# A mixture-of-experts stage whose slots are split by token tile: 32 slots per expert and tile in place of 64 per expert

## The diff under test

`CAP` becomes 32 and the slots are counted per token tile: an expert's 64 columns are 32 for the first tile of tokens and 32 for the second. If a tile has more than 32 tokens for an expert, there is a second pass. The gather of a tile's slots uses that tile's tokens only, for four experts (two pairs) in one matmul of 128 columns. The slots of a pair lie as 64 rows of the first tile and 64 of the second, so that a scatter matmul uses 64 rows for each tile's bank. `sel` of a pair is one 128x128 matrix, transposed once. Down uses four column tiles of 32. `sel` and `xg` are made once for two pairs; the routing weights of the slots are picked by VectorE in place of ScalarE.

```diff
-CAP = 64
+CAP = 32
+ROWS = TT * CAP
...
-        xg = [mid[:, D * i:D * i + D].rearrange("p (t n) -> p t n", t=KT) for i in range(2)]
-        sel = mid[:, 4 * D:4 * D + D // 2].bitcast(BF16).rearrange("p (t e s) -> p t e s", t=TT, e=OCT)
+        xg = [mid[:, 2 * D * i:2 * D * i + 2 * D].rearrange("p (t n) -> p t n", t=KT) for i in range(2)]
+        sel = mid[:, 4 * D:4 * D + D // 4].bitcast(BF16).rearrange("p (q t e s) -> p q t e s", q=OCT // 2, t=TT, e=2)
...
         hT = small[:, 512:768]
-        selT = [small[:, 768 + 128 * i:896 + 128 * i].bitcast(BF16) for i in range(2)]
+        selT = [small[:, 768 + 64 * i:832 + 64 * i].bitcast(BF16) for i in range(2)]
+        strip_junk = small[:, 896:896 + 2 * TT]
...
         HB, GB, YB = ps[4], ps[5], ps[6:8]
-        HB16 = HB[:, FF:FF + P].bitcast(BF16)
+        HB16 = HB[:, FF:FF + P // 2].bitcast(BF16)
+        HBW = HB[:, FF + P // 2:FF + P // 2 + 2 * TT]
+        strips = cst[:, C_STRIP:C_END]
 
...
+        def xg_rows(b, t):
+            return xg[b][:, t, :].rearrange("p (e t s) -> p t e s", t=TT, s=CAP)
+
+        def slot_rows(bank, a):
+            return bank[:, 2 * a * P:2 * a * P + 2 * P].rearrange("p (t e s) -> p t e s", t=TT, s=CAP)
+
...
-                free(mm(ps[7][:, NE:2 * NE], ones, emask[:, 0, :], True, False))
+                free(mm(ps[7][:, NE:2 * NE], tri_strict, emask[:, 1, :]))
                 assert not freed
-                mm(ps[7][:, NE:2 * NE], tri_strict, emask[:, 1, :], False, True)
-                mm(ps[7][:, 2 * NE:3 * NE], ones, emask[:, 0, :], True, False)
-                mm(ps[7][:, 2 * NE:3 * NE], ones, emask[:, 1, :], False, True).then_inc(rank_ready, 1)
+                mm(ps[7][:, 2 * NE:4 * NE], ones, emask[:, :, :]).then_inc(rank_ready, 1)
 
...
                     if half == 0:
                         pe.wait_ge(sts_ready, pairs + 1)
                         pe.wait_ge(y2_ready, pairs + 1)
-                    for tt in range(TT):
-                        for i in range(3):
-                            mm(ACC[tt * 2 + half][:, :], selT[q % 2][:, tt * P:tt * P + P],
-                               yp[:, i, half * 512:half * 512 + 512], False, False, skip_group_check=True)
-
-                def gather(gathers, q, half, bank=GB):
-
-                    if half == 0:
-                        pe.wait_ge(sel_ready, gathers + l + 1)
-                    elif bank is GB:
-                        pe.wait_ge(xg_act, gathers + 1)
-                    for t in range(4 * half, 4 * half + 4):
-                        for i in range(3):
-                            for tt in range(TT):
-                                m = mm(bank[:, t % 4 * P:t % 4 * P + P], xp[:, i, tt, t:D:KT], sel[:, tt, 2 * q:2 * q + 2, :],
-                                       i == 0 and tt == 0, i == 2 and tt == TT - 1)
+                    for i in range(3):
+                        for tt in range(TT):
+                            rows = slice(ROWS * tt, ROWS * tt + ROWS)
+                            mm(ACC[tt * 2 + half][:, :], selT[q % 2][rows, :], yp[rows, i, half * 512:half * 512 + 512],
+                               False, False, skip_group_check=True)
+
+                def gather(bank, ts, b):
+
+                    for a, t in enumerate(ts):
+                        for tt in range(TT):
+                            for i in range(3):
+                                m = mm(bank[:, 2 * a * P + tt * P:2 * a * P + tt * P + P], xp[:, i, tt, t:D:KT],
+                                       sel[:, 2 * b:2 * b + 2, tt, :, :], i == 0, i == 2)
                                 if freed:
                                     free(m)
-                    m.then_inc((gth0_ready, gth1_ready)[half], 1)
-
-                gather(base * ROUNDS * 4 + l, 0, 0)
-                gather(base * ROUNDS * 4 + l, 0, 1, HB)
-                pe.wait_ge(xg_dve, base * ROUNDS * 4 + l + 1)
+                    return m
+
+                first = base * ROUNDS * 4
+                pe.wait_ge(sel_ready, first + 4 * l + 2)
+                for f, bank in enumerate((GB, YB[0], HB, YB[1])):
+                    gather(bank, (2 * f, 2 * f + 1), 0).then_inc((gth0_ready, gth1_ready)[f % 2], 1)
+                pe.wait_ge(xg_act, first + 2 * l + 2)
+                pe.wait_ge(xg_dve, first + 2 * l + 2)
                 apart(pe)
                 with pe.Fori(base * ROUNDS, end * ROUNDS) as rnd:
                     for q in range(OCT // 2):
...
                         for slot in gu:
                             pe.wait_ge(ring_full[slot], (expert_gen(slot, q, l, rnd) + 1) * 16)
                         pe.wait_ge(sts_ready, n + 1)
-                        pe.wait_ge(xg_act, n + l + 1)
+                        pe.wait_ge(xg_act, n + 2 * l + 2)
+                        pe.wait_ge(xg_dve, n + 2 * l + 2)
                         for t in range(KT):
-                            if t == 4:
-                                pe.wait_ge(xg_dve, n + l + 1)
                             for e in range(2):
-                                m = mm(HB[64 * e:64 * e + 64, :], xg[q % 2][:, t, e * CAP:e * CAP + CAP],
+                                at = q % 2 * P + e * ROWS
+                                m = mm(HB[64 * e:64 * e + 64, :], xg[q // 2][:, t, at:at + ROWS],
                                        gu_view(gu[2 * e])[:, :, t, :], t == 0, t == KT - 1, tile_position=(0, 64 * e))
                                 if freed:
                                     free(m)
                         m.then_inc(gu_ready, 1)
                         freed.extend(gu)
-                        gather(n + l + 1, (q + 1) % 4, 0)
+                        if q % 2 == 0:
+                            pe.wait_ge(sel_ready, n + 4 * l + 4)
+                        fills = [(t, t + 1) for t in (q % 2 * 4, q % 2 * 4 + 2)]
+                        gather(GB, fills[0], 1 - q // 2).then_inc(gth0_ready, 1)
                         scatter(n, q + 3, 0)
                         pe.wait_ge(h_ready, n + 1)
                         for ft in range(2):
                             nc.tensor.transpose(HB[:, ft * P:ft * P + P], hb[:, ft:FF:2], ident)
-                        for tt in range(TT):
-                            nc.tensor.transpose(HB16[:, tt * P:tt * P + P], sel[:, tt, 2 * q:2 * q + 2, :], identb[:, :])
+                        nc.tensor.transpose(HB16[:, :], sel[:, q, :, :, :], identb[:, :])
 
                         own = (rnd % ROUNDS) * OCT + 2 * q
                         for i in range(3):
-                            for tt in range(TT):
-                                m = mm(HB[:, FF + P:FF + P + 2], sel[:, tt, 2 * q:2 * q + 2, :], wp[:, i, tt, bass.ds(own, 2)],
-                                       i == 0 and tt == 0, i == 2 and tt == TT - 1)
+                            m = mm(HBW, sel[:, q, :, :, :], wp[:, i, :, bass.ds(own, 2)], i == 0, i == 2)
                         m.then_inc(ht_ready, 1)
                         scatter(n, q + 3, 1)
-                        gather(n + l + 1, (q + 1) % 4, 1)
+                        pe.wait_ge(xg_act, n + 2 * l + 3)
+                        gather(GB, fills[1], 1 - q // 2).then_inc(gth1_ready, 1)
                         for slot in down:
                             pe.wait_ge(ring_full[slot], (expert_gen(slot, q, l, rnd) + 1) * 16)
                         pe.wait_ge(hts_ready, n + 1)
                         for half in range(2):
                             for ft in range(2):
-                                for e in range(2):
-                                    m = mm(YB[half][64 * e:64 * e + 64, :], hT[:, ft * P + e * CAP:ft * P + e * CAP + CAP],
-                                           down_view(down[e])[:, ft, half * 512:half * 512 + 512], ft == 0, ft == 1,
-                                           tile_position=(0, 64 * e))
-                                    if half and ft and e == 0:
-                                        m.then_inc(ring_free[down[0]], 1)
+                                for tt in range(TT):
+                                    for e in range(2):
+                                        strip, at = CAP * (2 * tt + e), ft * P + e * ROWS + tt * CAP
+                                        m = mm(YB[half][strip:strip + CAP, :], hT[:, at:at + CAP],
+                                               down_view(down[e])[:, ft, half * 512:half * 512 + 512], ft == 0, ft == 1,
+                                               tile_position=(0, strip))
+                                        if half and ft and tt and e == 0:
+                                            m.then_inc(ring_free[down[0]], 1)
                             m.then_inc(yb_ready, 1)
...
-                def gathered(gathers, b):
+                def gathered(gathers, bank, ts, b):
 
                     act.wait_ge(gth0_ready, gathers + 1)
-                    for t in range(4):
```

(82 more changed lines are left out.)

## The program it belongs to

```python
def swiglu(h, w_gate, w_up, w_down):
    return (jax.nn.silu(h @ w_gate) * (h @ w_up)) @ w_down
...
    for l in range(DEPTH):                                    # DEPTH = 2
        ...
        u = (x * (1.0 + sc2) + sh2).reshape(B * S, D)         # 256 x 1024
        y = moe(u, ...)         # top 8 of 64 experts per token, each swiglu 1024 -> 256 -> 1024,
                                # weighted sum, plus one shared swiglu
        x = layer_norm(DN_ALPHA * x + (1.0 + g2) * y, ln_g[l, 1], ln_b[l, 1])
```

## Where the time went without the edit

| | us |
|---|---|
| median of 3 runs (lowest, highest) | 1814.35 (1807.78, 1814.42) |
| span of the profiled execution | 1806.3 |
| PE busy (share of the span) | 1727.2 (96%) |
| PEld busy | 971.9 (54%) |
| DVE busy | 558.0 (31%) |
| ACT busy | 466.5 (26%) |
| PE's share of the chain that ended last | 93% |
| DMA read over the span | 533.39 MB, mean 296 GB/s |

### Profiler output for the unedited kernel

One profiled execution on the slowest core, in us unless ns is written; L12 is line 12 of the kernel. 1 busy time (PEld: TensorE's weight loads), 2 busy tenths in 40 slices (PEclk: granted clock), 3 DMA queues, 4 the chain that ended last, 5 costly groups with the idle time before them and its releaser, 6 DMA issues.

```text
span 1806.3 us, 28175 instructions
## 1 busy us (share of the span) xinstructions
PE 1727.2 (96%) x10622; PEld 971.9 (54%) x10688; DVE 558.0 (31%) x1254; ACT 466.5 (26%) x1037; POOL 45.3 (3%) x49
## 2 busy tenths in 40 slices
PE   5999999999999999999979999998999999999995
PEld 3476775745445544544535777665445445544542
DVE  0013333423333233333232133234333333333335
ACT  2012230222323323233220222121323323223232
POOL 2000000200000000000010000011000000000000
PEclk8999899899999999999989999999999999999998
DMA  9834563779999999999773258364999999999990
GB/s 341 317 117 152 222 233 128 308 280 381 371 379 378 371 380 371 377 370 376 283 253 140 94 186 318 120 271 194 374 380 375 374 372 383 371 373 378 376 362 24
DMA packets 116104, 535.22 MB, mean 296 GB/s; under 512 B 8928, under 2 KB 8976, under 8 KB 66128
## 3 DMA queue, kind: packets, MB, share of 16 engines
q1 hardware_dynamic: 114096, 529.54, 75.9%
q0 software_dynamic: 1952, 4.93, 0.9%
HBM read 533.39 MB, written 1.05 MB: 296 GB/s over the span
## 4 chain that ended last, share of the span: by engine, by line
PE 93%; DVE 3%; issue 1%; DMA 1%; ACT 1%; SPq 1%; DVEq 0%; PEldq 0%; ACTq 0%
PE ps L498 91%; DMA cst<-in_constants 1%; PE ps L866 1%; PE ps L693 1%; SPq L381 1%; DVE mid L1268 0%; PE ps L868 0%; PE ps L566 0%; DVE wide L1190 0%; ACT mid L913 0%; DVE wide L1178 0%; ACT wide L913 0%; PE ps L893 0%; DVE wide L1176 0%; DVE bst L1180 0%
## 5 line engine op out<-in xcount | busy, mean ns | idle before, releaser
L498 PE MATMUL ps<-ring,mid 128*64 128x512 f32 (+1 forms) x2208 | 524.1, 596 | 8.5 <-DVE mid L1293 4.7
L498 PEld LDWEIGHTS ps<-ring,mid 128*64 128x64 f32 (+1 forms) x2208 | 176.7, 141 | 333.5 <-issue 331.8
L498 PEld LDWEIGHTS ps<-mid,wide 128*128 128x128 bf16 x3168 | 211.8, 147 | 71.5 <-issue 51.9
L498 PE MATMUL ps<-ring,small 128*64 128x512 f32 x1024 | 233.8, 598 | 0.0
L498 PE MATMUL ps<-mid,wide 128*128 128x128 bf16 x3168 | 220.4, 226 | 5.7 <-DVE mid L1284 5.7
L498 PE MATMUL ps<-uT,ring 128*128 128x256 f32 (+1 forms) x1024 | 214.9, 369 | 0.5 <-ACT wide L913 0.5
L498 PEld LDWEIGHTS ps<-uT,ring 128*128 128x128 f32 x1024 | 181.2, 200 | 29.3 <-issue 8.1
L498 PE MATMUL ps<-wide,small 128*128 128x512 bf16 x726 | 178.4, 378 | 6.9 <-ACT wide L913 3.1
L913 ACT ACTIVATE wide<-ps,wslot 128x512 bf16<-128x512 f32 x128 | 87.9, 687 | 290.5 <-PE ps L498 290.5
L913 ACT ACTIVATE small<-ps 128x256 f32<-128x256 f32 (+2 forms) x160 | 64.8, 405 | 355.4 <-PE ps L498 293.9
L1320 DVE SCALAR_TENSOR_TENSOR wide<-ps,wslot,wide 128x512 f32<-128x512 f32 x128 | 96.1, 750 | 142.3 <-ACT wide L913 142.3
(11 more groups left out here) (144 smaller groups left out, 956.3 us busy)
## 6 DMA issues: line engine op xcount, KB each, us to landing
ring<-in_w_exp_gate SPq DMA_DIRECT2D x128, 1024.0 KB, 8.7
ring<-in_w_exp_up SPq DMA_DIRECT2D x128, 1024.0 KB, 10.7
ring<-in_w_exp_down SPq DMA_DIRECT2D x128, 1024.0 KB, 8.2
ring<-in_w_ada SPq DMA_DIRECT2D x56, 1024.0 KB, 8.0
ring<-in_w_in SPq DMA_DIRECT2D x40, 1024.0 KB, 13.8
ring<-in_w_o SPq DMA_DIRECT2D x8, 1024.0 KB, 13.2
ring<-in_w_br_fox SPq DMA_DIRECT2D x4, 1024.0 KB, 14.9
ring<-in_w_br_dil SPq DMA_DIRECT2D x4, 1024.0 KB, 6.7
```

Source lines behind the costliest of these rows:

```text
L498: return nc.tensor.matmul(dst, lhsT, rhs, start=start, stop=stop, **kw)
```

## Timing with the edit

The edit saved 7.5% of the run time.

The changed kernel took 1675.43 us (median of 4 runs, 1673.48 to 1679.12) against 1811.07 us (median of 4 runs) for the kernel before: ratio 0.9249, 95% interval 0.9225 to 0.9273, about 135 us less. The forecast was 1690 us in a range of 1662 to 1735.

What follows compares the result with a forecast made beforehand. TensorE's pace was to give way to weight loads, 15.05 us a pair. At 15.2 us a pair, a layer takes 469 us against 533, saving 127 us in all less 3: 1690 us, range 1662 to 1735.

Steps and rivals of the forecast that it cites:

- The limit moves to the loads: Expert stages: the path moves from TensorE to weight loads, 6.29 MB a pair at 418 GB/s, 15.05 us.
- TensorE waits in each pair: Expert stages: TensorE's need falls to about 13.6 us a pair, so it waits for gate/up of each pair.
- All three savings: TensorE's work per pair: gather 1.7 us less, scatter about 1.25 us less, a few small matmuls 0.15 us less.
- The small steps: A few small matmuls in each pair, taken from TensorE's work: 0.15 us.
- Row halves overlap: Scatter: matmuls on two row halves overlap, halving its 2.5 us; if not, TensorE needs 14.8 us, end nearly the same.
- Down on four column tiles costs the same: Down in each pair: twice the matmuls, but four column tiles run together, so still 3.5 us.
- The sum of a layer: Expert stage per layer: 7.1 + 452 + about 6 makes 465, taken as 469 us, against 533; gain 64.
- The other two terms: Layer sum: 7.1 us until ring slots come free, and 30 pairs of loads at 15.05 us, 452 us.
- The 3 us for a longer first select and gather: First select and gather get longer: 3 us taken off the 127 us gain.
- The other side: A tile has over 32 tokens for one expert: another 32-pair pass, about 480 us, total about 2,170; slower 0.07.

## Review

### Why the time fell by 135 us, and what the prediction had right and wrong

**The main cause.** TensorE set the pace of the expert stages and got less to do: a pair of experts went from 16.64 to 14.42 us. With half of the down weights left unloaded (a sixth of the traffic), the old kernel's layer-1 stage took 542.75 us, unchanged from 542.8: there the loads cost nothing and TensorE's work alone set the time. 1.33 us a pair come from the gather, whose matmuls went from 48 to 24; doing each of them twice in the new kernel brought 92 us back (1767.5 against 1675.4 us). 1.09 us come from the scatter, whose matmuls on the two row halves of the array overlap; with both put on one half, a half scatter took 1.39 in place of 0.75 us and layer 1's stage 509.6 in place of 476.0 us. The other steps of a pair take back 0.20 us. With the pairs at which the loop turns, the mean saving is 2.26 us, 145 us over 64 pairs; about 6 us a layer of it are lost again, as TensorE then waits for loads.

**The limit moves to the loads: right, but only for the last part of each stage.** The prediction set a floor of 6.29 MB a pair at 418 GB/s, 15.05 us. The loads ran at 422 GB/s, 14.91 us. With a third of the gather left out of the changed kernel TensorE's need fell by another 0.49 us a pair and the kernel took 1676.6 against 1675.4 us: nothing was gained, and TensorE's waits for weights went from 8.0 to 37.6 us.
The Trainium skill, "HBM Reference", section "Specifications (TRN2)", puts a core that streams alone at about 425 GB/s. The 422 GB/s of this trace agree.

**TensorE waits in each pair: wrong.** The prediction gave TensorE a need of 13.6 us a pair, 1.4 us under the floor. It is 14.42 us, and 14.49 with the loop's turns, 0.4 us under it. All three savings were put too high. The gather gave 1.33 us for the 1.7 forecast: the 1.69 us that was halved lasts to the end of the last matmul, which overlaps the next step, where from start to start a half gather took 1.53 and 1.58 us. The scatter gave 1.09 us for 1.25 (2.59 us before, 1.50 after). The small steps, put at 0.15 us less, took with gate/up and down 0.20 us more. From start to start, half of both would have been 2.85 us, and 2.42 were gained. The records put 0.35 of the missing 0.43 us at four places in a pair where 128-row and 64-row matmuls now follow each other: each of these passages takes 0.07 to 0.09 us more than before (from the last scatter matmul to the next step's start, 0.31 in place of 0.22 us). With the scatter on one row half they show the same 0.31 us.

With so small a difference, the two pairs that lie ready in the ring when the stage begins lasted for 20 of the 32 pairs. Up to there TensorE ran without a wait; only then did pairs go at the loads' 14.9 us. With a third of the gather left out, and so 0.9 us a pair under the floor, the first wait came after 10 pairs, which agrees. The 31 intervals from first to last gate/up of layer 1 came to 520.95 us before and 456.56 after. With half of the down weights left unloaded, and 1.7 us added for the faster first gate/up, they came to 450.95 us, so waits for loads cost 5.6 us. TensorE's idle time that the trace puts down to these loads, 4.5 us in layer 1, is part of that.

**Row halves overlap: right, and the forecast that it hardly matters was wrong.** The prediction said that without overlap TensorE would need 14.8 us and the end be nearly the same. With all scatter matmuls on one row half a pair took 15.70 us, above the floor, and the stage 34 us longer.
The Trainium skill, "TensorE: Matmul & The Clock Gate", "Part 3: Packing small matmuls — row/col tiling", says that most of the array sits idle under a matmul of fewer than 128 rows, and that several such matmuls can run in it at the same time. The pair of measurements, 0.75 us on two row halves and 1.39 us on one, agrees.

**Down on four column tiles costs the same: right within 0.1 us.** Down took 3.57 us against 3.48 us before, for twice as many matmuls.

**The sum of a layer: close by errors that cancel.** The forecast was 533 us now and 469 after. Measured: 542.8 and 476.0. Both forecasts left out the ends of the stage. Before the change the last pair took 21.8 us and the first 18.4, not 16.7. After it, the last down weights landed at 823.7 us and the stage ended at 838.5: 14.8 us, where the sum had 6. The last gate/up had waited for its own weights until 819.08 us, and a whole pair of TensorE's work and the last scatter, 19.4 us, came behind it. The other two terms were near: 9.2 us from the stage's start to the first load's issue, where 7.1 had been put until a slot comes free, and 452 us from there to the last landing, where 30 pairs of loads had been put at 456. The gain, 64 us forecast, was 67. The 3 us for a longer first select and gather were near: the stretch between the two stages grew by 2.6 us, from 337.9 to 340.5.

**The other side, a second pass, did not happen, and its price was sized about right.** The prediction named a second pass over all experts, at 480 us, as the strongest way to a slower kernel. 128 gate loads show that 32 slots held every tile's tokens. When altered data did force a second pass in the new kernel with half its down loads, it took 2132 us, about 470 us above the 1662 expected of it without one. That pass went at TensorE's pace of 14.42 us a pair, where the forecast had the loads' 15.05.

### What to carry to other kernels

A busy share of 96% with loads at 372 GB/s was two limits 11% apart (16.7 and 14.9 us a pair). Before costing a cut to the first, work out the second from its undisturbed rate in short windows (418 GB/s here, not the mean of 372), and stop cutting where they meet: here another half microsecond a pair bought nothing. And when an experiment alters data in a kernel whose work depends on the data, read the part ahead of the alteration, by stage, not the total.

### What was not expected of the hardware

- The order of matmuls on separate row halves did not matter. Issued as three on one half and then three on the other, six took 0.76 us, the same as taking turns (0.75 us). Matmuls on one half start 0.215 us apart, so had the fourth started only after the third had, about 1.1 us would have been needed. What lets the second group start so early stays open: the records show starts in twos, 0.01 us apart, but don't tell the banks or row halves apart.
  The Trainium skill, in "TensorE: Matmul & The Clock Gate", "Part 3: Packing small matmuls — row/col tiling", has matmuls start and end strictly in program order. The 0.76 us doesn't fit that with this spacing, and the measurement decides.
- Six 64-row matmuls on one and the same half took 1.39 us, no less than six 128-row matmuls before the change (1.29 and 1.30 us). Both start 0.215 us apart; the extra 0.1 us lies between the last of them and the next step, where 64-row matmuls give way to 128-row ones.
- Passing between 128-row and 64-row matmuls took 0.07 to 0.09 us more than passing between the same steps with 128 rows throughout, four times a pair: 0.35 us of a pair's 14.42. (One of the four rests on the start inferred for the unrecorded matmul.)
- Loads at 422 in place of 375 GB/s did not slow TensorE: gate/up kept its 7.09 us, and pairs without a wait were 14.42 us apart at both 422 and 361 GB/s.
